# One product of 512 columns for the high weights, in the feed-forward, output and second-MLP tiles

## The diff under test

For the tiles `wo`, `hg`, `hu`, `dn`, `pg` of the first block, and `o` and the second layer's `w1` and `w2` of the second, the high weights meet the high and the low activations in one product of 512 columns, which are two runs of 256 columns in memory. The low weights meet the high activations in a product of 256 columns, added to the first half of the bank. The two halves of the bank are added on eviction: where the result goes to the residual stream by two additions on VectorE, elsewhere by a copy of the second half into SBUF on ScalarE and an addition on VectorE. In the second MLP the square moves from ScalarE to VectorE.

```diff
+            def wide_product(b, both_acts, k_tiles, lay, base, wait_k=None):
+                for k in range(k_tiles):
+                    w_hi, w_lo, opens = weights(lay, base, 1)
...
+                    both = both_acts(k)
+                    if k < k_tiles - 1:
+                        first = nc.tensor.matmul(b[:, 0:512], w_hi, both, start=(k == 0), stop=False)
+                        nc.tensor.matmul(b[:, 0:256], w_lo, both[:, 0], start=False, stop=False)
+                    else:
+                        first = nc.tensor.matmul(b[:, 0:256], w_lo, both[:, 0], start=False, stop=False)
+                        last = nc.tensor.matmul(b[:, 0:512], w_hi, both, start=False, stop=True)
...
+                def move_low(t, slot):
+                    keep_ahead(t)
+                    act.wait_ge(gemm_done, lay * N_TILES + TILE_NO[t] + 1)
+                    sc.activation(tile(low_out, slot), half(bank[TILE_NO[t] % N_BANKS]), ACT.Copy)\
+                        .then_inc(low_moved, 1)
...
+                def whole_rows(b, n, slot):
+                    dve.wait_ge(low_moved, lay * N_LOW + n + 1)
+                    v.tensor_tensor(half(b), b[:, 0:256], tile(low_out, slot), ALU.add)
+                    v.drain()
+                    return v.tensor_tensor(half(b), half(b), rstd_x, ALU.mult)
...
-                        v.tensor_tensor(half(b), b[:, 0:256], rstd_x, ALU.mult).then_inc(gate_scaled, 1)
+                        whole_rows(b, 2 * (t[1] * HALF_T + j), 0).then_inc(gate_scaled, 1)
...
+                        v.tensor_tensor(tile(x, j), b[:, 0:256], tile(x, j), ALU.add)
+                        v.drain()
+                        last = v.tensor_tensor(tile(x, j), half(b), tile(x, j), ALU.add)
...
+                                z = tile(tmp, j % 2)
+                                dve.wait_ge(low_moved2, q * QT + j + 1)
+                                v.tensor_tensor(z, b[:, 0:256], tile(low_out2, j % 2), ALU.add).then_inc(tiles_out, 1)
+                                v.drain()
+                                v.scalar_tensor_tensor(out=hid_home[j % 3][:, a], in0=z, scalar=0.0, in1=z,
+                                                       op0=ALU.max, op1=ALU.mult).then_inc(hid_squared, 1)
```

More of the change, by code:

```diff
@@ L463 @@
 FREE_BANKS = N_BANKS
+WIDE = ("wo", "hg", "hu", "dn", "pg")
+N_LOW = 2 * FF_T + 8
 FREE_SLOTS = 3
@@ L564, in build @@
         silu_c = AR[:, 14848:15872]
+        low_out = att[:, 512:1024]
         rows = att[:, 1280:1792]
         svec = att[:, 0:32]
+        x_hi_lo, b_hi_lo = (AR[:, a:a + 4096].rearrange("p (s n) -> p s n", s=2) for a in (0, 4096))
+        f_hi_lo = AR[:, 8192:8192 + 2 * HALF_T * 256].rearrange("p (s n) -> p s n", s=2)
+        hi_lo = {"hg": x_hi_lo, "hu": x_hi_lo, "wo": b_hi_lo, "pg": b_hi_lo, "dn": f_hi_lo}
         branch_in = [(lru_hi, lru_lo), (mo_hi, mo_lo), (fo_hi, fo_lo)]
@@ L589, in build @@
         probs2 = (pr2[:, 0:512], pr2[:, 512:1024], tmp[:, 0:512])
-        m32, var2 = squares[:, 0:512], squares[:, 512:1024]
+        low_out2, var2 = squares[:, 0:512], squares[:, 512:1024]
         o32b = take(256)
@@ L598, in build @@
         oh_hi, oh_lo = AR[:, 8192:10240], AR[:, 12288:14336]
+        m_hi_lo, hid_hi_lo = (AR[:, a:a + 8192].rearrange("p (s n) -> p s n", s=2) for a in (0, 8192))
         def C2(name):
@@ L660, in build @@
         hid_ready, hhi_ready = sem("hid_ready"), sem("hhi_ready")
+        low_moved = sem("low_moved")
+        low_moved2, hid_squared = sem("low_moved2"), sem("hid_squared")
         x_new = sem("x_new")
@@ L755, in weights @@
                 return whi[chunk % RING][:, cols], wlo[chunk % RING][:, cols], opens
+            def wide_product(b, both_acts, k_tiles, lay, base, wait_k=None):
+                for k in range(k_tiles):
+                    w_hi, w_lo, opens = weights(lay, base, 1)
+                    if wait_k is not None:
+                        wait_k(k)
+                    both = both_acts(k)
[5 more added lines that the diff above has]
+                        last = nc.tensor.matmul(b[:, 0:512], w_hi, both, start=False, stop=True)
+                    if opens:
+                        first.then_inc(slots_used, 1)
+                return last
             def product(out_ap, hi_act, lo_act, k_tiles, lay, base, wait_k=None):
@@ L900, in gemm @@
                             pe.wait_ge(plo_ready, lay + 1)
-                        last = product(b[:, 0:256], lambda k: tile(hi, k), lambda k: tile(lo, k), n, lay, base, wait_k)
+                        if kind in WIDE:
+                            acts = hi_lo[kind]
+                            last = wide_product(b, lambda k: acts[:, :, k * 256:(k + 1) * 256], n, lay, base, wait_k)
+                        else:
+                            last = product(b[:, 0:256], lambda k: tile(hi, k), lambda k: tile(lo, k), n, lay, base,
+                                           wait_k)
                     last.then_inc(gemm_done, 1)
@@ L1030, in gemm2 @@
                         wait_k = (lambda k: pe.wait_ge(m_split, first_split + k + 1)) if t[2:] == (0, 0) else None
-                        last = product(o, part(m_hi), part(m_lo), KT, 0, base2, wait_k)
+                        if l == 0:
+                            last = product(o, part(m_hi), part(m_lo), KT, 0, base2, wait_k)
+                        else:
+                            last = wide_product(b, lambda k: m_hi_lo[:, :, k * 512 + 256:(k + 1) * 512], KT, 0, base2,
+                                                wait_k)
                     else:
@@ L1034, in gemm2 @@
                         wait_k = (lambda k: pe.wait_ge(act2_lo, done + k + 1)) if t[3] == 0 else None
-                        last = product(o, part(hid_hi), part(hid_lo), QT, 0, base2, wait_k)
+                        if l == 0:
+                            last = product(o, part(hid_hi), part(hid_lo), QT, 0, base2, wait_k)
+                        else:
+                            last = wide_product(b, lambda k: hid_hi_lo[:, :, k * 512 + 256:(k + 1) * 512], QT, 0,
+                                                base2, wait_k)
                 elif kind == "q":
@@ L1079, in gemm2 @@
                     wait_k = (lambda k: pe.wait_ge(o2_lo, k + 1)) if t[1] == 0 else None
-                    last = product(b[:, 0:256], lambda k: tile(oh_hi, k), lambda k: tile(oh_lo, k), KT, 0, base2,
-                                   wait_k)
+                    last = wide_product(b, lambda k: hid_hi_lo[:, :, k * 256:(k + 1) * 256], KT, 0, base2, wait_k)
                 last.then_inc(gemm_done, 1)
@@ L1222, in of_tile @@
                     elif kind == "hg":
-                        keep_ahead(t)
+                        move_low(t, 0)
                         act.wait_ge(gate_scaled, lay * (FF_T + 8) + t[1] * HALF_T + j + 1)
@@ L1227, in of_tile @@
                     elif kind == "hu":
+                        move_low(t, 1)
                         act.wait_ge(hid_ready, lay * FF_T + (t[1] * HALF_T + j + 1))
@@ L1416, in hidden2 @@
                     for j in range(QT):
+                        done = (l * QUARTERS + q) * QT + j
+                        if l == 1:
+                            ahead2(("w1", l, q, j))
+                            act.wait_ge(gemm_done, FIRST_GEMM2 + TILE_NO2[("w1", l, q, j)] + 1)
+                            b = bank[(FIRST_TILE2 + TILE_NO2[("w1", l, q, j)]) % N_BANKS]
+                            sc.activation(tile(low_out2, j % 2), half(b), ACT.Copy).then_inc(low_moved2, 1)
+                            act.wait_ge(hid_squared, q * QT + j + 1)
+                            sc.activation(side(hid_hi, j, 1), hid_home[j % 3][:, one_side], ACT.Copy)\
+                                .then_inc(act2_hi, 1)
+                            continue
                         moved_out2(("w1", l, q, j))
-                        a = both_sides if l == 0 else one_side
-                        done = (l * QUARTERS + q) * QT + j
+                        a = both_sides
                         if j >= 3:
@@ L1724, in of_tile @@
                         scaled(t, tile(fk, j), rstd_x)
[L1725 to L1730, removed]
+                    elif kind in ("wo", "dn"):
+                        b = arrived(t)
+                        v.tensor_tensor(tile(x, j), b[:, 0:256], tile(x, j), ALU.add)
+                        v.drain()
+                        last = v.tensor_tensor(tile(x, j), half(b), tile(x, j), ALU.add)
+                        if kind == "wo" or t[1] == 1:
+                            last.then_inc(x_new, 1)
+                        else:
+                            left(last, t)
                     elif kind == "hg":
                         b = arrived(t, drain=True)
-                        v.tensor_tensor(half(b), b[:, 0:256], rstd_x, ALU.mult).then_inc(gate_scaled, 1)
+                        whole_rows(b, 2 * (t[1] * HALF_T + j), 0).then_inc(gate_scaled, 1)
                     elif kind == "hu":
```

(23 more changed lines are left out.)

## What the kernel has to compute

```python
h = rmsnorm(x, ffn_norm)                       # (256, 1024)
gate, up = split(h @ w_gate_up)                # 2816 columns each
x = x + (silu(gate) * up) @ w_down
...
x = x + sigmoid(h @ w_ple_gate) * (p @ w_ple)
...
h_lat = h_lat + g1 * (attention @ w_o)
h_lat = h_lat + g2 * (square(relu(m @ w1)) @ w2)
```

## Where the time went without the edit

| | before |
|---|---|
| median of 3 runs | 2063.09 us (2056.41 to 2064.56) |
| the profiled execution | 2063.15 us, span 2061.4 us |
| PE busy | 1858.9 us (90%), 12966 products |
| DVE / ACT / POOL busy | 880.7 (43%) / 960.9 (47%) / 1317.3 us (64%) |
| mean granted clock of TensorE | 0.943 |
| low parts of a chunk on POOL (L729) | 447, 2964 ns each |
| products of L763, L766, L767 | 3556 each |
| chain that ended last | issue 33%, PE 32%, POOL 31%, DVE 2%, ACT 1% |

### Its profile

How to read it: one execution, slowest core, us unless ns; L and a number is a source line. 1 busy time by engine, 2 the same in 40 slices (tenths; PEclk the granted TensorE clock), 3 DMA queues, 4 the chain that set the end, 5 groups by cost and what they waited for, 6 DMA issues and landing times.

```text
span 2061.4 us, 36518 instructions
## 1 busy us (share of the span) xinstructions
PE 1858.9 (90%) x12966; PEld 1717.9 (83%) x12966; DVE 880.7 (43%) x1959; ACT 960.9 (47%) x1403; POOL 1317.3 (64%) x451
## 2 busy tenths in 40 slices
PE   5997998999979889999999955799999988889997
PEld 5886898999969877999999944688888866778997
DVE  3677444323335685453223377321121256443223
ACT  5634556544665435556445653533232343355443
POOL 6664588988886744698988952544444433136885
PEclk9999999999989898999999966899999989898999
DMA  6443355665554532465656651423232222124553
GB/s 218 154 154 103 116 187 189 209 201 195 199 194 144 177 116 90 154 210 195 208 189 201 205 177 48 141 93 102 90 102 95 97 79 88 39 70 138 185 185 110
DMA packets 67873, 301.31 MB, mean 146 GB/s; under 512 B 7424, under 2 KB 9728, under 8 KB 67584
## 3 DMA queue, kind: packets, MB, share of 16 engines
q1 hardware_dynamic: 66240, 296.69, 43.2%
q10 hardware_dynamic: 1472, 2.43, 0.3%
HBM read 298.04 MB, written 1.05 MB: 145 GB/s over the span
## 4 chain that ended last, share of the span: by engine, by line
issue 33%; PE 32%; POOL 31%; DVE 2%; ACT 1%; DVEq 1%; POOLq 1%; ACTq 0%
POOL wlo L729 31%; PE bank L763 10%; PE bank L766 10%; PE bank L767 10%; PE bank L1071 0%; DVE bank L1992 0%; PE bank L1074 0%; PE bank L1075 0%; PE bank L1110 0%; POOLq L733 0%; PE bank L1098 0%; DVE split_acts L1523 0%; DVEq L2151 0%; ACT bank L1395 0%; ACTq L1404 0%
## 5 line engine op out<-in xcount | busy, mean ns | idle before, releaser
L729 POOL TENSOR_TENSOR wlo<-raw,whi 128x1280 fp32r<-128x1280 f32 x447 | 1317.1, 2964 | 724.5 <-ACT whi L1144 722.8
L763 PE MATMUL bank<-split_acts,whi 128*128 128x256 f32 (+1 forms) x3556 | 1099.0, 309 | 75.8 <-DVE split_acts L1523 49.0
L766 PE MATMUL bank<-split_acts,whi 128*128 128x256 f32 (+1 forms) x3556 | 1084.3, 305 | 0.0
L767 PE MATMUL bank<-split_acts,wlo 128*128 128x256 f32 (+1 forms) x3556 | 1082.9, 305 | 0.0
L763 PEld LDWEIGHTS bank<-split_acts,whi 128*128 128x128 f32 x3556 | 696.7, 196 | 122.1 <-issue 60.3
L1144 ACT ACTIVATE whi<-raw 128x1280 fp32r<-128x1280 f32 x447 | 562.8, 1268 | 412.0 <-PE bank L763 349.1
L766 PEld LDWEIGHTS bank<-split_acts,whi 128*128 128x128 f32 x3556 | 697.8, 196 | 22.6 <-issue 0.2
L767 PEld LDWEIGHTS bank<-split_acts,wlo 128*128 128x128 f32 x3556 | 697.1, 196 | 23.2
L775 PE MATMUL bank<-whi,split_acts 128*128 128x256 f32 x384 | 112.3, 322 | 42.1 <-POOL wlo L729 39.5
L2024 DVE SCALAR_TENSOR_TENSOR acts<-bank,acts 128x256 f32<-128x256 f32 x120 | 54.1, 480 | 222.4 <-PE bank L767 222.4
L2038 DVE TENSOR_SCALAR acts<-bank 128x512 f32<-128x512 f32 (+1 forms) x64 | 35.7, 558 | 203.2 <-PE bank L767 203.2
(11 more groups left out here) (234 smaller groups left out, 1535.4 us busy)
## 6 DMA issues: line engine op xcount, KB each, us to landing
raw<-in_stream SPq DMA_DIRECT2D x448, 640.0 KB, 3.8
acts<-in_x SPq DMA_DIRECT2D x1, 1024.0 KB, 6.4
acts<-in_ctx ACTq DMA_DIRECT2D x1, 1024.0 KB, 7.4
out<-acts SPq DMA_DIRECT2D x8, 128.0 KB, 2.0
acts<-in_const ACTq DMA_DIRECT2D x1, 832.0 KB, 10.0
acts<-in_const SPq DMA_DIRECT2D x1, 772.0 KB, 9.0
acts<-in_p ACTq DMA_DIRECT2D x2, 256.0 KB, 5.4
acts<-in_par SPq DMA_DIRECT2D x1, 86.0 KB, 2.0
```

The costliest lines, as they stand in the source:

```text
L729: nc.gpsimd.tensor_tensor(wlo[slot][:, :], raw[slot][:, :], whi[slot][:, :].bitcast(F32), ALU.subtract).then_inc(lo_ready, 1)
L763: first = nc.tensor.matmul(out_ap, w_hi, hi_act(k), start=(k == 0), stop=False)
L766: nc.tensor.matmul(out_ap, w_hi, lo_act(k), start=False, stop=False)
L767: last = nc.tensor.matmul(out_ap, w_lo, hi_act(k), start=False, stop=(k == k_tiles - 1))
```

## Forecast, written ahead of the run

TensorE was taken to set the pace in the changed stages. 25 us saved, less 8 us at stage drains and some 3 us for GpSimd, gave net -14 us: 2050 us predicted, range 2038 to 2063.

## On the chip

New time over old: 1.0299, so slower.

| | before | after |
|---|---|---|
| median | 2063.41 us (2056.41 to 2064.56, 4 runs) | 2123.39 us (2121.46 to 2125.86, 4 runs) |
| ratio to before | | 1.0299, 95% interval 1.0273 to 1.0324 |
| span of the profiled execution | 2061.4 us | 2120.5 us |
| mean granted clock | 0.943 | 0.935 |
| products on TensorE | 12966 | 11078 |

A forecast was written before the change was run, and what follows sets the result against it.

The forecast's parts named there:

- 25 us saved on TensorE: Changed stages: one product start fewer per weight block, 0.347 instead of 0.360 us, 1888 blocks at 13.3 ns.
- 8 us where the longer evictions show at the ends of stages: Before norms, at first down products and layer ends: about 16 drains at 0.5 us expose the longer evictions.
- 3 us for GpSimd falling behind: Near the modulation blocks: GpSimd, 91% busy preparing weights, falls behind the faster TensorE, costing some 3 us.
- Both engines have room, and four banks rotate, so inside a run of tiles this hides.: Evictions in changed tiles: VectorE's added 0.43 us and ScalarE's 0.38 us copy stay hidden except at drains.
- The rival that was named: 44 gate-and-up pairs each expose 0.9 us through late ScalarE: 40 us against 25 gives 2078 us; slower had 0.10.

## Afterwards

### Why the prediction was wrong

The prediction was 2050 us: 25 us saved on TensorE, by one product less per weight block, less 8 us where the longer evictions show at the ends of stages and 3 us for GpSimd falling behind. The kernel took 2123.39 us, 60 more than before: 49.3 us more in the last layer's MLP of the second block, 5.1 and 5.0 us more in the two layers of the first.

**The main cause: the square of the last MLP, moved to VectorE with both operands in SBUF, waits for GpSimd.** SBUF is the memory that GpSimd's operands lie in too; the banks of the products lie in PSUM. The square of relu had been ScalarE's. As one VectorE instruction of 256 columns it takes 2.36 us in the median instead of 0.43, since it ends only after GpSimd's running instruction on the weights (2.96 us each, one per ten blocks) has ended. The eviction of a tile then takes 4.24 us a round in the mean, against 2.82 us of products. With one of the square's two operands in PSUM, at the price of one more addition, the square took 0.43 us and the kernel 2078.10 us; with that addition alone and the square's operands unchanged it took 2122.79 us. So 45 of the 60 us hang on where one operand lies.

The Trainium skill says this in "SBUF — State Buffer", section "Who interferes with whom": "A DVE instruction with two SBUF inputs contends with a GpSimd instruction that reads SBUF, not with one that only writes it". The trace agrees: 26 of 32 squares started beside a running GpSimd instruction, and each of these ended 0.28 to 0.30 us after it. That GpSimd's reads and not its writes are in the way, no run here shows, as its instruction does both.

**The step that failed** was "Both engines have room, and four banks rotate, so inside a run of tiles this hides." It priced what was added, a copy of 0.38 us and an addition of 0.43 us, and these prices held (374 and 433 ns). It left out what was moved, the square, and it compared busy shares where the order of waits decides. The profile before had a warning that wasn't used. Some of VectorE's subtractions for the low parts have both operands in SBUF. Its timeline has one of 256 columns beside GpSimd and one without it:

```profile
198.31 2.95 POOL L729 TENSOR_TENSOR wlo<-raw,whi 128x1280 fp32r<-128x1280 f32 x1 [6.84 <-ACT whi L1144]
...
199.67 1.86 DVE L1523 TENSOR_TENSOR split_acts<-acts,split_acts 128x256 fp32r<-128x256 f32 x1 [0.48 <-ACT split_acts L1210]
...
207.26 0.42 DVE L1523 TENSOR_TENSOR split_acts<-acts,split_acts 128x256 fp32r<-128x256 f32 x1 [0.48 <-ACT split_acts L1210]
```

The first ends 0.27 us after GpSimd's instruction (201.53 against 201.26 us). Of the 32 such subtractions of 256 columns in the kernel before, ten take 1.73 to 2.57 us, and each of the ten ends 0.27 to 0.29 us after a GpSimd instruction; twenty take 0.42 or 0.43 us. So the wait could have been read, with its size, from the kernel before.

**How the square's 2 us became 49 us in its stage.** Two losses add up: TensorE stands idle for 39.3 us of the stage, where it never did before, and its products keep it busy 10.0 us longer, though there are 1023 instead of 1535. It waits for VectorE's low parts 44.2 us in this MLP and the norm ahead of it, against 11.5 us with the operand in PSUM. And at the end of each quarter of the MLP, where two or three waits of 2.6 to 4.2 us follow each other, its granted clock fell to 0.50. The timeline of the changed kernel right after such waits:

```profile
1911.18 0.63 PE L775 MATMUL bank<-split_acts,whi 128*128 128x512 f32 x1
1911.61 0.41 PE L776 MATMUL bank<-split_acts,wlo 128*128 128x256 f32 x1
1911.82 0.63 PE L775 MATMUL bank<-split_acts,whi 128*128 128x512 f32 x1
```

A block, one product of 512 and one of 256 columns, takes 0.64 us there instead of 0.352. The granted clock is 0.50 between 1911 and 1914 us, the lower of TensorE's two levels, 1.2 GHz, after it had stood still for 9.2 of the 11.4 us before 1909.74. Over the stage the granted clock is 0.88, with the operand in PSUM 0.97.

**The rival that was named, ScalarE late by 0.9 us in each gate-and-up pair, was partly right.** With the square's operand in PSUM, 15.9 us were left over the kernel before. They vanished (2062.19 us) when the gate and up tiles got their old product and eviction back. ScalarE copies, waits for VectorE, works and copies again in one order with the weights; a pair's round had become 6.49 us where TensorE's products take 5.63. The size was not 40 us: over ten pairs in a row the round is 6.43 us in the mean, against an estimated 6.0 us of TensorE's work with the modulation tiles between, and TensorE waits only four times, 5.6 us in the first layer and 5.7 in the second, where it does not with the old gate and up tiles. That ScalarE's order makes these waits is read from the timelines; no run takes the copy away alone.

**The saving on TensorE was mis-sized.** A block is one 128x128 piece of the weights; 13.3 ns were expected for each, from the steps of equal products (120 ns at 256 columns, 227 ns at 512). Alternating with a narrow product, the wide one took 235 ns and the narrow one 117, a gain of 8 ns: 15 us over 1888 blocks instead of 25. That the wide product's columns are two runs of memory is not the reason: with one run it took 235 ns too. So by this estimate even a hidden eviction would have brought under 1%. With the 832 blocks of the gate, up and layer-end gate tiles put back and the square's operand in PSUM, 1056 changed blocks should still save 8 us; the kernel stood at 0.9998 of before, and the last MLP there took 194 us instead of 189.

**What held in part:** the 3 us for GpSimd falling behind and the 8 us for the ends of stages. In the first layer's feed-forward TensorE waits for GpSimd 1.7 and 1.5 us where there had been one wait of 1.2. But ahead of the 1.5 us GpSimd had itself stood idle for 2.38 us, waiting for ScalarE's high parts, and with the old gate and up tiles that wait is gone: ScalarE was late there, not GpSimd. The drains ahead of the down tiles appeared (1.25 and 2.10 us in the first layer), and behind the second of them the granted clock was 0.68 for 5 us (540 to 545 us), where it had been 1.00. They are part of the 5 us that each layer of the first block lost in place of gaining 5.

### What to carry to other kernels

When work moves to VectorE, look where each operand lies before pricing it: beside a GpSimd whose operands lie in SBUF too, one operand in PSUM made the same instruction 0.43 instead of 2.36 us, even with an extra addition to put it there. Count an eviction that goes back and forth between two engines as a round (copy, answer, next step, and what else stands in that engine's list), and compare the round with TensorE's time per tile; busy times of 51 us on VectorE and 67 us on ScalarE in 110 us don't show that it is too long. And price a product in the sequence in which it will run, not from a run of equal ones.

### What was not expected of the hardware

- A square of 256 columns on VectorE with both operands in SBUF that starts beside GpSimd's instruction on the weights, which reads and writes SBUF, ends 0.28 to 0.30 us after it, in 52 of 52 cases of two kernels; without overlap it takes 0.43 us. With one operand in PSUM it takes 0.43 us in 32 of 32 cases, 26 of them beside GpSimd.
- Products of 512 and 256 columns in turn take 235 and 117 ns, a run of equal ones 227 and 120 ns, at the same granted clock of 1.00.
